# Weight sums of a seven-product matrix multiplication: from VectorE's subtractions to accumulating transfers

**Trace summary.** How to read it: one execution, slowest core, us unless ns; L and a number is a source line. 1 busy time by engine, 2 the same in 40 slices (tenths; PEclk the granted TensorE clock), 3 DMA queues, 4 the chain that set the end, 5 groups by cost and what they waited for, 6 DMA issues and landing times.

```text
span 1039.5 us, 15365 instructions
## 1 busy us (share of the span) xinstructions
PE 1029.7 (99%) x6088; PEld 903.0 (87%) x6088; DVE 842.2 (81%) x1173; ACT 599.5 (58%) x836; POOL 105.2 (10%) x160
## 2 busy tenths in 40 slices
PE   9999999999999999999999999999999999999997
PEld 7888888988998998998888788889888988988985
DVE  4498788699899689688987667797899798698697
ACT  6311356565574574575765565547664774674675
POOL 0346201000000000001013000000000000000003
PEclk9999999999999999999999999999999999999999
DMA  8698979226745745633998633166056557447423
GB/s 325 138 397 288 296 201 253 81 52 222 209 126 162 192 132 163 184 98 95 369 276 231 198 97 117 46 204 263 1 125 206 162 137 201 149 132 202 148 51 111
DMA packets 37110, 182.97 MB, mean 176 GB/s; under 512 B 5808, under 2 KB 5936, under 8 KB 22960
## 3 DMA queue, kind: packets, MB, share of 16 engines
q1 hardware_dynamic: 23184, 108.57, 29.7%
q0 software_dynamic: 13568, 72.91, 28.2%
q10 hardware_dynamic: 288, 0.52, 0.1%
HBM read 137.20 MB, written 27.33 MB: 158 GB/s over the span
## 4 chain that ended last, share of the span: by engine, by line
PE 92%; DVE 2%; DMA 2%; ACT 1%; POOL 1%; issue 1%; ACTq 0%; POOLq 0%; DVEq 0%
PE bank L769 29%; PE bank L771 29%; PE bank L770 29%; PE bank L974 1%; PE bank L952 1%; PE bank L792 1%; PE bank L937 1%; DMA big<-big 1%; DMA raw<-sevens 1%; DMA raw<-weights 1%; DVE w_l L1505 1%; DVE big L1944 0%; PE bank L996 0%; POOL big L745 0%; DVE a_l L1718 0%
## 5 line engine op out<-in xcount | busy, mean ns | idle before, releaser
L1116 ACT ACTIVATE w_h<-big 128x1024 fp32r<-128x1024 f32 x210 | 221.7, 1058 | 215.9 <-PE bank L771 215.8
L769 PE MATMUL bank<-a_h,w_h 128*128 128x256 f32 (+1 forms) x892 | 294.7, 330 | 0.0
L771 PE MATMUL bank<-a_h,w_l 128*128 128x256 f32 (+1 forms) x892 | 292.9, 328 | 0.0
L770 PE MATMUL bank<-a_l,w_h 128*128 128x256 f32 (+1 forms) x892 | 292.8, 328 | 0.0
L1505 DVE TENSOR_TENSOR w_l<-big,w_h 128x1024 fp32r<-128x1024 f32 x210 | 252.5, 1230 | 21.8 <-ACT w_h L1116 21.8
L769 PE MATMUL bank<-w_h,hx 128*128 128x512 f32 x568 | 221.9, 391 | 0.2 <-DVE w_l L1505 0.2
L770 PE MATMUL bank<-w_l,hx 128*128 128x512 f32 x568 | 221.1, 389 | 0.0
L771 PE MATMUL bank<-w_h,hx 128*128 128x512 f32 x568 | 221.0, 389 | 0.0
L769 PEld LDWEIGHTS bank<-a_h,w_h 128*128 128x128 f32 x892 | 169.6, 190 | 16.3 <-DVE w_l L1848 0.4
L771 PEld LDWEIGHTS bank<-a_h,w_l 128*128 128x128 f32 x892 | 169.6, 190 | 14.9
L770 PEld LDWEIGHTS bank<-a_l,w_h 128*128 128x128 f32 x892 | 169.6, 190 | 14.5
(11 more groups left out here) (188 smaller groups left out, 1244.9 us busy)
## 6 DMA issues: line engine op xcount, KB each, us to landing
big<-blocks SPq DMA_DIRECT2D x56, 1024.0 KB, 4.9
big<-big POOLq DMA_DIRECT2D x30, 1024.0 KB, 7.6
raw<-weights SPq DMA_DIRECT2D x52, 512.0 KB, 7.6
raw<-t_sums SPq DMA_DIRECT2D x16, 512.0 KB, 3.7
t_sums<-sevens POOLq DMA_DIRECT2D x6, 1024.0 KB, 12.5
t_sums<-t_sums POOLq DMA_DIRECT2D x6, 1024.0 KB, 12.5
raw<-sevens SPq DMA_DIRECT2D x12, 512.0 KB, 7.2
bias_tiles<-big POOLq DMA_DIRECT2D x8, 632.0 KB, 9.5
```

The costliest lines, as they stand in the source:

```text
L769: nc.tensor.matmul(dst, sh, mh, start=start, stop=False, skip_group_check=again)
L770: nc.tensor.matmul(dst, sh, ml, start=False, stop=False, skip_group_check=again)
L771: return nc.tensor.matmul(dst, sl, mh, start=False, stop=stop, skip_group_check=again)
L1116: nc.scalar.activation(wh_all[:, w % SLOTS, :], src, ACT.Copy).then_inc(w_hi, 1)
```

**Old kernel.**

| | before |
|---|---|
| median of 3 runs | 1040.94 us (1040.78 to 1041.46) |
| the profiled execution | 1041.41 us |
| its span | 1039.5 us |
| TensorE busy | 1029.7 us (99%) |
| TensorE weight load busy | 903.0 us (87%) |
| VectorE busy | 842.2 us (81%) |
| ScalarE busy | 599.5 us (58%) |
| GpSimd busy | 105.2 us (10%) |
| granted TensorE clock | 0.999 |
| moved by DMA | 182.97 MB, mean 176 GB/s |

**Computes.**

```python
def sqrelu_mlp(h, w_up, w_down):
    a = jax.nn.relu(h @ w_up)
    return (a * a) @ w_down

def reference(x, norm_mix, conv_w_in, conv_w, conv_w_out, attn_w_qkv, attn_rpb,
              attn_w_o, norm_mlp, mlp_w_up, mlp_w_down, norm_final):
    for i in range(DEPTH):
        h = rmsnorm(x, norm_mix[i])
        j = i // N_MIXERS
        if i % N_MIXERS == 0:
            x = x + short_conv_mixer(h, conv_w_in[j], conv_w[j], conv_w_out[j])
        else:
            x = x + neighborhood_attention_2d(h, attn_w_qkv[j], attn_rpb[j], attn_w_o[j])
        h = rmsnorm(x, norm_mlp[i])
        x = x + sqrelu_mlp(h, mlp_w_up[i], mlp_w_down[i])
    return rmsnorm(x, norm_final)
```

**Change tried.** T1 is made by a transfer that adds Y11 onto Y12's room. T2 = T1 + Y22 is VectorE's only sum, moved into the seventh product of the matrix in front. For T3 the quarter Y12 is loaded a second time, into Y11's room once P1 is split, and Y22 is added onto it by a transfer. T4 = Y21 + T2 as before. All four sums are plain additions now; some of the input sums, and of the sums of products, change their sign in exchange. In the diff below hunks of which only the sign of an operand changes are left out (`relu_square`, `in_sums`, `s_block`, `evict`), and `minus_both` is the new helper that they share.

```diff
@@ source(w)
             role, there, count = {"P1": ("Y11", *loaded(q, "Y11")), "P2": ("Y21", *loaded(q, "Y21")),
-                                  "P3": ("Y22", *loaded(q, "Y22")), "P5": ("Y12", t_sum, 2 * q + 1),
-                                  "P6": ("T2", t_sum, 2 * q + 2), "P7": ("Y11", t3_in, 16 * (q + 1)),
+                                  "P3": ("Y22", *loaded(q, "Y22")), "P5": ("Y12", t1_in, 16 * (q + 1)),
+                                  "P6": ("T2", t_sum, q + 1), "P7": ("Y11", t3_in, 16 * (q + 1)),
                                   "P4": ("Y21", t4_in, 16 * (q + 1))}[name]
@@ GpSimd
+            def first_sum(q):
+
+                at = ROOMS[q]
+                pool.wait_ge(*loaded(q, "Y12"))
+                pool.wait_ge(*loaded(q, "Y11"))
+                pool.dma_start(room[at["Y12"]], room[at["Y11"]], accum_op=ALU.add).then_inc(t1_in, 16)
+
             def add_sums(q):
 
                 at = ROOMS[q]
-                pool.wait_ge(t_sum, 2 * q + 2)
+                pool.wait_ge(t1_in, 16 * (q + 1))
                 pool.wait_ge(w_split, part_end(q, "P1"))
-                pool.dma_start(room[at["Y11"]], room[at["T2"]], accum_op=ALU.add).then_inc(t3_in, 16)
+                pool.dma_start(room[at["Y11"]], blocks[q, Y_ROLES.index("Y12")]).then_inc(y_again, 16)
+                pool.wait_ge(*loaded(q, "Y22"))
+                pool.wait_ge(y_again, 16 * (q + 1))
+                pool.dma_start(room[at["Y11"]], room[at["Y22"]], accum_op=ALU.add).then_inc(t3_in, 16)
+                pool.wait_ge(t_sum, q + 1)
                 pool.wait_ge(w_split, part_end(q, "P2"))
                 pool.dma_start(room[at["Y21"]], room[at["T2"]], accum_op=ALU.add).then_inc(t4_in, 16)
...
+            first_sum(0)
             negative_in(0, 0)
...
             for q in range(1, SEQ_ATTN):
+                first_sum(q)
                 add_sums(q)
...
             for q in range(SEQ_ATTN, N_MATRIX):
+                first_sum(q)
                 add_sums(q)
@@ VectorE
-            def sums_of_y(q, i):
+            def sum_of_y(q):
 
                 at = ROOMS[q]
-                if i == 0:
-                    dve.wait_ge(*loaded(q, "Y12"))
-                    dve.wait_ge(*loaded(q, "Y11"))
-                    nc.vector.tensor_tensor(room[at["Y12"]], room[at["Y12"]], room[at["Y11"]], ALU.subtract).then_inc(t_sum, 1)
-                else:
-                    dve.wait_ge(*loaded(q, "Y22"))
-                    if q:
-                        dve.wait_ge(w_split, part_end(q - 1, "P4" if q in (1, SEQ_ATTN) else "P3"))
-                    dve.wait_ge(t_sum, 2 * q + 1)
-                    nc.vector.tensor_tensor(room[at["T2"]], room[at["Y12"]], room[at["Y22"]], ALU.subtract).then_inc(t_sum, 1)
+                dve.wait_ge(*loaded(q, "Y22"))
+                if q:
+                    dve.wait_ge(w_split, part_end(q - 1, "P4" if q in (1, SEQ_ATTN) else "P3"))
+                    dve.wait_ge(t3_in, 16 * q)
+                dve.wait_ge(t1_in, 16 * (q + 1))
+                nc.vector.tensor_tensor(room[at["T2"]], room[at["Y12"]], room[at["Y22"]], ALU.add).then_inc(t_sum, 1)
+
+            def minus_both(dst, left, right):
+
+                return nc.vector.scalar_tensor_tensor(out=dst, in0=left, scalar=-1.0, in1=right, op0=ALU.mult, op1=ALU.subtract)
@@ up_seven
-                    if pos == 5:
-                        sums_of_y(q + 1, 1)
                     if pos == 6:
                         s_block(tc, 0)
                         s_block(tc, 1)
                         s_block(tc, 2)
                         x_block(tc, "P5")
+                        sum_of_y(q + 1)
...
-                    if pos == 3:
-                        sums_of_y(q + 1, 0)
@@ second
-                    if pos == 5:
-                        sums_of_y(seq_of(tc) + 1, 1)
+                    if pos == 6:
+                        sum_of_y(seq_of(tc) + 1)
                     evict(tc, pos)
-                    if pos == (4 if tc in BY_UNIT else 3) and n is None:
-                        sums_of_y(seq_of(tc) + 1, 0)
@@ mlp, and the same for matrix 0 in the loop over W_B
-                    if 0 < m < 3:
-                        sums_of_y(seq_of(tc), m - 1)
+                    if m == 2:
+                        sum_of_y(seq_of(tc))
```

More of the change, by code:

```diff
@@ L421, in encoder @@
         y_in = {role: sem(f"{role}_in") for role in Y_ROLES}
+        t1_in = sem("t1_in")
+        y_again = sem("Y12_again")
         t3_in = sem("t3_in")
@@ L1194, in relu_square @@
             def relu_square(tb, i, src, dst):
-                nc.scalar.activation(dst, src, ACT.Relu).then_inc(c_relu, 1)
+                nc.scalar.activation(dst, src, ACT.Relu, scale=-1.0 if i in (1, 2) else 1.0).then_inc(c_relu, 1)
                 act.wait_ge(c_relu, 4 * tb + i + 1)
@@ L1527, in sums_of_x @@
                 steps[0] = steps[0] + 1
-                nc.vector.tensor_tensor(S1[:, k, :], hraw[:, k, right], hraw[:, m, right], ALU.add).then_inc(chain, 1)
+                nc.vector.tensor_tensor(S1[:, k, :], hraw[:, m, right], hraw[:, k, right], ALU.subtract).then_inc(chain, 1)
                 x_first(tc, m)
@@ L1531, in sums_of_x @@
                 steps[0] = steps[0] + 1
-                nc.vector.tensor_tensor(S2[:, k, :], hraw[:, k, left], S1[:, k, :], ALU.subtract).then_inc(chain, 1)
-                nc.vector.tensor_tensor(hraw[:, k, right], hraw[:, k, right], hraw[:, k, left], ALU.subtract)
+                minus_both(S2[:, k, :], hraw[:, k, left], S1[:, k, :]).then_inc(chain, 1)
+                nc.vector.tensor_tensor(hraw[:, k, right], hraw[:, k, left], hraw[:, k, right], ALU.subtract)
                 dve.wait_ge(chain, steps[0])
-                nc.vector.tensor_tensor(hraw[:, m, left], hraw[:, m, left], S2[:, k, :], ALU.add).then_inc(s_ready, 1)
+                minus_both(hraw[:, m, left], hraw[:, m, left], S2[:, k, :]).then_inc(s_ready, 1)
             def x_rest(tc, pos):
@@ L1568, in in_sums @@
                 elif i == 1:
-                    nc.vector.tensor_tensor(t1, t0, t1, ALU.add).then_inc(in_sum, 1)
-                    link(nc.vector.tensor_tensor(t0, t0, u_part("P1", False).bitcast(f32), ALU.subtract))
+                    nc.vector.tensor_tensor(t1, t1, t0, ALU.subtract).then_inc(in_sum, 1)
+                    link(nc.vector.tensor_tensor(t0, u_part("P1", False).bitcast(f32), t0, ALU.subtract))
                 elif i == 2:
-                    nc.vector.tensor_tensor(t0, t0, u_part("P1", True).bitcast(f32), ALU.subtract).then_inc(in_sum, 1)
+                    nc.vector.tensor_tensor(t0, t0, u_part("P1", True).bitcast(f32), ALU.add).then_inc(in_sum, 1)
                 elif i == 3:
@@ L1576, in in_sums @@
                 elif i == 4:
-                    nc.vector.tensor_tensor(t1, t0, t1, ALU.subtract).then_inc(in_sum, 1)
+                    minus_both(t1, t0, t1).then_inc(in_sum, 1)
                 elif i == 5:
@@ L1581, in in_sums @@
                 else:
-                    nc.vector.tensor_tensor(t0, t0, t1, ALU.add).then_inc(in_sum, 1)
+                    minus_both(t0, t0, t1).then_inc(in_sum, 1)
             def in_rest(n, i):
@@ L1607, in s_block @@
                     dve.wait_ge(xb_ready, 4 * tb + 3)
-                    nc.vector.tensor_tensor(x22, x21, x22, ALU.add).then_inc(sb_ready, 1)
+                    nc.vector.tensor_tensor(x22, x22, x21, ALU.subtract).then_inc(sb_ready, 1)
                 elif i == 1:
-                    nc.vector.tensor_tensor(x21, x21, x11, ALU.subtract).then_inc(sb_ready, 1)
+                    nc.vector.tensor_tensor(x21, x11, x21, ALU.subtract).then_inc(sb_ready, 1)
                 elif i == 2:
                     dve.wait_ge(sb_ready, 4 * tb + 1)
-                    nc.vector.tensor_tensor(x11, x11, x22, ALU.subtract).then_inc(sb_ready, 1)
+                    minus_both(x11, x11, x22).then_inc(sb_ready, 1)
                 else:
                     dve.wait_ge(sb_ready, 4 * tb + 3)
-                    nc.vector.tensor_tensor(x12, x12, x11, ALU.add).then_inc(sb_ready, 1)
+                    minus_both(x12, x12, x11).then_inc(sb_ready, 1)
             def up_seven(n, c):
@@ L1645, in up_seven, with add @@
                         x_block(tc, "P1")
-            def add(index, t, f, b):
+            def add(index, t, f, b, negative=False):
                 if index > 1:
@@ L1651, in add @@
                 cols = slice(512 * f, 512 * f + 512)
-                nc.vector.tensor_tensor(xs[:, t, cols], bank[b][:], xs[:, t, cols], ALU.add).then_inc(adds, 1)
+                if negative:
+                    nc.vector.tensor_tensor(xs[:, t, cols], xs[:, t, cols], bank[b][:], ALU.subtract).then_inc(adds, 1)
+                else:
+                    nc.vector.tensor_tensor(xs[:, t, cols], bank[b][:], xs[:, t, cols], ALU.add).then_inc(adds, 1)
             def evict(tc, pos):
@@ L1666, in evict @@
                     src = banks[:, 512 * b:512 * b + 1024].rearrange("p (t n) -> p t n", t=2)
```

(8 more changed lines are left out.)

**After the run.** New time over old: 1.0115, so slower.

The kernel became slower: 1053.07 us median (1052.88 to 1053.82) against 1040.86 us (1040.47 to 1041.46) of the kernel before in the same comparison, ratio 1.0115, 95% interval 1.0103 to 1.0128.

What follows compares the result with a forecast made beforehand. The prediction took TensorE, busy 1029.7 of 1039.5 us, to bound the kernel. It summed 1040.9 - 0 (VectorE work removed) + 0 to 1 us and forecast 1041.2 us, range 1040.0 to 1046.0.

Steps and rivals of the forecast that it cites:

- TensorE is the bound: Whole kernel: TensorE busy 1029.7 of 1039.5 us, its matmuls waiting 0.2 us for split weights, so less VectorE work gains nothing.
- one sum removed, none of it on TensorE's path, and two transfers added for each matrix: Weight sums of 15 matrices: VectorE loses 2.29 us each, 34 us in all; added an accumulating transfer (7.6 us) and load (4.9 us).
- the reload of Y12 and the sum onto it land about when ScalarE wants P7's weights: Source of P7: load and sum follow each other, 0.9 + 4.9 + 0.9 + 7.6 = 14.3 us, just about when ScalarE wants it.
- 0 to 3 us of lateness: Source of P7: expected lateness of the chained load and sum, hidden in ScalarE's lead over TensorE.
- the reserve: ScalarE refills slots about three units ahead of TensorE: 8.2 us, less about 3.5 us for rounding and splitting, leaves 4 to 5 us.
- similar reserves: T1, now made by transfer: claimed to have reserves similar to those behind P7's source; no separate size given.
- the strongest way to slower: P7's chain lands over 5 us late in most matrices, holding TensorE 0.5 us in each of 15: about 1048 us; slower overall 0.28.

**Why the prediction was wrong.**

The prediction said 1041.2 us, range 1040.0 to 1046.0, with 0.28 for slower; measured were 1053.07 us.

The main cause of the measured outcome is the move of VectorE's remaining weight sum (T2, 2.28 us) into the seventh product of the matrix in front, ahead of the split that the next matrix's third unit waits for. With that move alone, in the kernel before and with no transfer changed, the kernel took 1052.01 us; with the whole change but the sum cut to 8 of 2048 columns, 1042.33 us, against 1041.39 us of the kernel before beside them. In the profile after it shows as six waits of TensorE for `w_l`, 8.8 us in all, where the profile before had 0.2 us.

Point by point:

- That TensorE is the bound, so that work taken from VectorE gives nothing back by itself. This held. With the whole change but the moved sum cut to 8 columns VectorE was 43.9 us less busy than before (798.3 against 842.2 us), and the time was level.
- That the change is one sum removed, none of it on TensorE's path, and two transfers added for each matrix. This is the step that failed. It priced the sum that goes and the transfers that come, and left the sum that is moved out, which put it at 0 us without a reason. A move has a price of its own. In the kernel before the moved sum stood ahead of a wait for banks, and the VectorE stretch behind that wait (bank addition, splits, block sums; from 831.97 us without idle time) ended with the split at 842.27 us, 0.7 us before TensorE took the unit at 843.00 us. Putting 2.28 us into that stretch makes 2.28 - 0.7 = 1.6 us of waiting, and 1.6 us is what the starts of the matmuls in the kernel after show; six times that is 9.6 us. The trace of the kernel before held all of this.
- That the reload of Y12 and the sum onto it land about when ScalarE wants P7's weights, 14.3 us after P1 is split, and that 0 to 3 us of lateness are hidden. Hidden they were, but the sizes were partly luck. The 14.3 us counted each issue of 0.9 us twice, as a time to landing runs from the start of the issue: 4.9 + 7.6 is 12.5 us. In the kernel after the reload was issued at 844.08 us, the sum onto it at 849.66 us, and such sums take 7.0 us to landing (median, 8.4 at most), so 12.6 us. But with the moved sum cut to 8 columns one chain took 17.6 us (301.78 us to 319.4 us), and ScalarE waited for T3's sum in five places, 4.1 us at most; ScalarE's start was then 3.4 us later than its step of 2.72 us puts it. TensorE still did not wait for any of them, so the reserve, put at 4 to 5 us, covered this too.
- That T1, now by transfer, has similar reserves. It did as long as only the split of P5 wanted it: T1's transfer takes 11.6 us to landing (median; 7.6 was the median of the two transfers before), and with the sum in the seventh product VectorE waited only once for it in the kernel after (4.6 us). It has no reserve for a sum in the sixth product: with the sum put back there, and all else as in the kernel after, the kernel took 1049.96 us, and VectorE waited 16.3 us for such transfers, in eight places.
- That the strongest way to slower is lateness of T3, 0.5 us in each of 15 matrices, about 1048 us. The kernel became slower in another way: by 1.5 us of waiting in six places, at the third unit of the next matrix, and by VectorE's order instead of a transfer.

What is left is small: of the 12.4 us between the two profiled executions 10.7 us lie in the two MLPs. About 1.2 us lie in the attention, where one load of weights just ahead of MLP 1 took 15.21 us to landing and stands in the chain that ended last. That stretch was 0.5 to 1.2 us longer in every kernel with the transfers, each time with such a load (14.8 to 15.2 us) in that chain, and 0.2 us shorter in the one with the moved sum alone, without it; this points at the traffic, but it was not taken apart by a run.

**What to carry to other kernels.**

An engine that is 81% busy on average can be 100% busy in the 11 us that matter. Before moving an instruction, read the timeline of its engine at both places: at the old one look for the idle time that it stood in, at the new one for the distance from the last wait to the next thing that the bounding engine needs. Price a moved instruction like an added one, less the slack at its new place; here 2.28 us less 0.7, six times. And when a sum is handed to a transfer, ask where its reader can still stand: with T1 landing 11.6 us (median) after its issue, the reader put back into the place where it had been free made the kernel 8.6 us slower than before.

**What the runs showed of the hardware.**

- Reading idle time: VectorE's idle time before the banks' addition grew (35.1 to 48.3 us before the group), which looks like relief, while TensorE's waits for `w_l` grew by 8.6 us. The idle time and the full stretch were neighbours, 838.86 us being the border.
- In the kernel with more traffic, accumulating transfers of 1 MB took longer: the median to landing rose from 7.6 to 10.9 us, and that of plain loads of 1 MB by SyncE from 4.9 to 7.5 us. The same kind of sum took 7.0 us (median) as T3, 11.4 us as T4 (7.6 us before) and 11.6 us as T1, up to 21.7 us. T4's and the next T1 are at times issued 0.5 us apart; what share of the longer times comes from that was not measured.
- `scalar_tensor_tensor` on 128x1024 float32, with a constant as its scalar, took 1220 ns, no more than the plain `tensor_tensor` of that size, 1218 to 1224 ns; at this size the changed signs cost nothing.
